# Gate columns in sixteen half visits by seven products, with the weight differences on DVE in the first half

## The diff under test

All 2048 gate columns now go through sixteen half visits: eight visits of 256 columns over the first half of the contraction (four chunks each), whose sums go to a scratch in HBM (`gate_p`), and eight over the second half, which load them back, add, scale, apply the sigmoid and store. Half visits 0, 1 and 8 are plain (four blocks, eight three-matmul products a chunk), the other thirteen by seven products. The plain ones cover the time in which the input sums of their half are built: four for the first half during visits 0 and 1, four for the second during 7 and 8, in the same buffers. DVE makes the weight blocks' differences for half visits 2 to 7, with three operations in place of four, GpSimd for 9 to 15. The sixth token group is gone, so the last token group's normalisation runs beside the rotary key and half visit 0. PSUM banks go round in a list; the stores of the gates move from GpSimd's queue to SyncE's.

```diff
-NGV = 6
+NGV = 8
+GPV = CPG // 2
+NHV = 2 * NGV
-NG = 4
-GORDER = ((4, 5, 6, 0, 1, 2, 3, 7),) + (tuple(range(CPG)),) * (NGV - 1)
+NG = GPV
+GATE_PLAIN = (0, 1, NGV)
...
+                if i == 2 and NGV - 1 <= visit < NHV - 1:
+                    load_partial(visit + 1)
+                if i == 2 and NGV + 1 <= visit < NHV:
+                    store_gates(visit - 1)
...
+            for n in range(CH_GATE, CH_MEM):
+                if gate_unit(n)[0] <= NGV:
+                    continue
+                parts = w_raw[:, n % RAW, 0:896].rearrange("p (i n) -> p i n", n=P)
+                t1, w22, w21, t2, t4 = (parts[:, i, :] for i in (0, 3, 4, 5, 6))
+                pool.wait_ge(w_loaded[n % RAW], 16 * (n // RAW + 1))
+                steps.did(g.tensor_tensor(parts[:, 0:3:2, :], parts[:, 2:4, :], parts[:, 1:3, :], ALU.subtract))
+                steps.settle()
+                steps.did(g.tensor_tensor(t2, w22, t1, ALU.subtract))
+                steps.settle()
+                g.tensor_tensor(t4, w21, t2, ALU.subtract).then_inc(z_made, 1)
...
+            def build(u):
+
+                j, x = u % GPV, x_tmp[u]
+                if u == 1:
+                    dve.wait_ge(t_stored, 16 * NPOST)
+                if u in (2, 3):
+                    dve.wait_ge(g_low, gate_built("turn", u - 1))
+                if u == 3:
+                    dve.wait_ge(kr_saved, 16)
+                if u >= GPV:
+                    dve.wait_ge(w_used, CH_GATE + (NGV - 1) * GPV + j + 1)
+                do(v.tensor_tensor(x[:], h_hi[:, 2 * u:2 * u + 2, :].bitcast(F32), h_lo[:, 2 * u:2 * u + 2, :].bitcast(F32),
+                                   ALU.add))
+                x11, x21, x12, x22 = (x[:, k, half * HALF:(half + 1) * HALF] for k in range(2) for half in range(2))
+                s1, s2, s4 = (gs[j][:, i, :] for i in range(3))
                 do(v.tensor_tensor(s1, x21, x22, ALU.add))
                 do(v.tensor_tensor(s2, s1, x11, ALU.subtract))
+                do(v.tensor_tensor(s4, x12, s2, ALU.subtract))
+                v.tensor_tensor(x12, x11, x21, ALU.subtract).then_inc(g_sums, 1)
...
             def gate_z(n):
 
-                if not is_gate(n) or gate_pair(n) >= NG:
+                if not by_products(gate_unit(n)[0]) or gate_unit(n)[0] > NGV:
                     return
...
+                do(v.tensor_tensor(parts[:, 0:3:2, :], parts[:, 2:4, :], parts[:, 1:3, :], ALU.subtract))
+                do(v.tensor_tensor(t2, w22, t1, ALU.subtract))
+                v.tensor_tensor(t4, w21, t2, ALU.subtract).then_inc(z_made, 1)
...
+            def gate_first(visit):
+
+                y = gate_y(visit)
+                dve.wait_ge(p1_kept, kept_before[visit] + 1)
+                dve.wait_ge(gp_loaded[visit % 2], 32 * ((visit - NGV) // 2 + 1))
+                gate_drain(visit, y[:, 0, :], P1, y[:, 0, :])
+                gate_drain(visit, g_part[:, 0, :], P6, g_part[:, 0, :])
+
+            def gate_second(visit):
+
+                at_, y = drained_before[visit], gate_y(visit)
+                a_, b_ = g_part[:, 0, :], g_part[:, 1, :]
+                dve.wait_ge(drained, at_ + D_P6)
+                gate_drain(visit, b_, P5, a_)
+                gate_drain(visit, a_, P7, a_)
+                dve.wait_ge(drained, at_ + D_P5)
+                steps.did(v.tensor_tensor(y[:, 1, :], b_, y[:, 1, :], ALU.add))
+                gate_drain(visit, b_, P7, b_)
+                gate_drain(visit, y[:, 0, :], P2, y[:, 0, :])
                 steps.settle()
+                gate_drain(visit, y[:, 1, :], P3, y[:, 1, :])
+
+            def gate_third(visit):
+
+                at_, y = drained_before[visit], gate_y(visit)
+                dve.wait_ge(drained, at_ + D_P7_AGAIN)
+                steps.did(v.tensor_tensor(y[:, 2, :], g_part[:, 0, :], y[:, 2, :], ALU.add))
+                v.tensor_tensor(y[:, 3, :], g_part[:, 1, :], y[:, 3, :], ALU.add).then_inc(drained, 1)
+                steps.settle()
+                gate_drain(visit, y[:, 2, :], P4, y[:, 2, :])
...
+            low_kr(CH_KR + 1)
+            todo = post(G_MQ)
+            todo[0]()
             low(CH_GATE)
+            for step in todo[1:-1]:
+                step()
             for n in range(CH_GATE, CH_MEM):
                 visit, i = gate_unit(n)
+                if i == GPV - 1 and by_products(visit) and visit >= NGV:
+                    gate_first(visit)
+                if i == 0 and visit == NGV + 1:
+                    gate_plain(NGV)
                 low(n + 1)
+                if i == GPV - 1 and by_products(visit):
+                    if visit < NGV:
+                        partial_sums(visit)
+                    else:
+                        gate_second(visit)
+                if i == 0 and visit >= 1 and by_products(visit - 1):
+                    if visit <= NGV:
+                        partial_end(visit - 1)
+                    else:
+                        gate_third(visit - 1)
+                if n == CH_GATE:
+                    todo[-1]()
+                if visit == 0 and i in (1, 2):
+                    build(i - 1)
...
+                if visit == NGV - 1 and i in (1, 2):
+                    build(3 + i)
+                if visit == NGV:
+                    if i == 0:
+                        build(6)
+                        sums_low(4)
+                    elif i == 1:
+                        build(7)
+                        sums_low(5)
...
+                if visit > NGV and i == 0:
+                    gate_scales(visit - 1)
+                if visit > NGV and i == 2:
+                    gate_times(visit - 1)
+                if visit == NHV - 1:
+                    memory_low(i)
                 if n + 2 < CH_MEM:
                     gate_z(n + 2)
```

More of the change, by code:

```diff
@@ L364, in layer @@
         g_stored = [sem(f"g_stored{q}") for q in range(4)]
+        gp_loaded = [sem(f"gp_loaded{i}") for i in range(2)]
         kr_saved, kr_loaded = sem("kr_saved"), sem("kr_loaded")
@@ L423, in gate_pair, with by_products @@
         def gate_pair(n):
[L425 to L430, removed]
-        def gate_blocks_to(n):
[L434 to L442, removed]
+            visit, i = gate_unit(n)
+            return visit // NGV * GPV + i
+        def by_products(visit):
+            return visit not in GATE_PLAIN
@@ new lines, in gate_columns, with gate_outputs @@
+        def gate_columns(n):
+            return slice(0, 896) if by_products(gate_unit(n)[0]) else slice(P, 5 * P)
+        def gate_blocks_to(n):
+            return sum(by_products(gate_unit(m)[0]) for m in range(CH_GATE, n + 1))
+        def gate_outputs(visit):
+            return PRODUCTS if by_products(visit) else tuple(range(4))
+        kept_before, summed_before, drained_before = [0], [0], [0]
+        for visit in range(NHV):
+            kept, drains = (1, (7, 9)[visit // NGV]) if by_products(visit) else ((4, 0), (0, 4))[visit // NGV]
+            kept_before.append(kept_before[-1] + kept)
+            drained_before.append(drained_before[-1] + drains)
+            summed_before.append(summed_before[-1] + len(gate_outputs(visit)) - 1)
@@ new lines, in layer, with gate_summed, gate_freed @@
+        G_KEPT, O_SUMMED, O_DRAINED = kept_before[NHV], summed_before[NHV], drained_before[NHV]
+        def gate_summed(visit, p):
+            return summed_before[visit] + p + 1
+        GD_FIRST = {P6: 1, P5: 2, P7: 4, P2: 5, P3: 6, P4: 7}
+        GD_FIRST_STORED = (5, 6, 7, 3)
+        def gate_freed(visit, p):
+            if visit < NGV and (p == P1 or not by_products(visit)):
+                return p1_kept, kept_before[visit] + p + 1
+            if not by_products(visit):
+                return drained, drained_before[visit] + p + 1
+            return drained, drained_before[visit] + (GD_FIRST if visit < NGV else FREED)[p]
@@ new lines, in layer @@
+        gate_bank, bank_wait = {}, {}
+        free = [(b, (acc_free, TT * NGROUP)) for b in (4, 5, 6, 7, 2, 3)] + [(b, (kr_raw, 1)) for b in (0, 1)]
+        for visit in range(NHV):
+            for p in gate_outputs(visit):
+                gate_bank[visit, p], bank_wait[visit, p] = free.pop(0)
+            free += [(gate_bank[visit, p], gate_freed(visit, p)) for p in gate_outputs(visit)]
+        gate_store, stores = {}, [0, 0, 0, 0]
+        for visit in range(NHV):
+            last = visit == NHV - 1
+            for q in range(4 if visit < NGV or last else 2):
+                slot = (4 * visit + q) % 3 if visit < 2 else q
+                stores[slot] += 16
+                gate_store[visit, q] = g_stored[slot], stores[slot]
@@ L444, in z_landed, with gate_built @@
+        def gate_built(kind, u):
+            return G_BUILDS.index((kind, u)) + 1
+        gate_y = lambda visit: gy_even if visit >= NGV and visit % 2 == 0 else gy
         def z_landed(c):
@@ L454, in unit @@
             return c // OPV // NCOL * OPV + c % OPV
[L456 to L459, removed]
         def drained_to(visit, p):
```

(209 more changed lines are left out.)

388 lines of the change are left out of this document (161 added, 227 removed).

## The program it belongs to

```python
h = rms_norm(x, g_in)
proj = h @ w_in
(a_q, a_k, a_v, a_gate, b_cq, b_ckv, b_kr, b_gate, m_q, m_gate) = jnp.split(proj, points, axis=-1)
...
out_a = swa_sink_attention(qa, ka, va, a_sinks) * jax.nn.silu(a_gate)
...
out_b = mla_attention(qb_nope, qb_rope, kb_nope, kb_rope, vb) * jax.nn.silu(b_gate)
...
out_m = memory_cross_attention(qm, km, vm) * jax.nn.silu(m_gate)
mixed = jnp.concatenate([out_a, out_b, out_m], axis=-1)
return x + mixed @ w_o
```

## Baseline

| what | before |
|---|---|
| median of 3 runs | 1450.16 us (1446.52 to 1450.61) |
| profiled execution: time, span | 1448.77 us, 1446.5 us |
| TensorE matmul busy | 1416.9 us (98%), 7026 matmuls |
| TensorE weight load | 1170.8 us (81%) |
| DVE busy | 848.2 us (59%) |
| ScalarE busy | 525.8 us (36%) |
| GpSimd busy | 273.5 us (19%) |
| TensorE share of the chain that ended last | 83% |
| granted TensorE clock, mean | 0.997 |

### Its profile

How to read it: one execution, slowest core, us unless ns; L and a number is a source line. 1 busy time by engine, 2 the same in 40 slices (tenths; PEclk the granted TensorE clock), 3 DMA queues, 4 the chain that set the end, 5 groups by cost and what they waited for, 6 DMA issues and landing times.

```text
span 1446.5 us, 18335 instructions
## 1 busy us (share of the span) xinstructions
PE 1416.9 (98%) x7026; PEld 1170.8 (81%) x7026; DVE 848.2 (59%) x1271; ACT 525.8 (36%) x932; POOL 273.5 (19%) x300
## 2 busy tenths in 40 slices
PE   9999999999999999999999999889999999999998
PEld 8888888888888877888888887756889788877887
DVE  3433241261534547654555958898788877796666
ACT  4560220313013222222224645797558522232221
POOL 1001000200201010000001114210002255454443
PEclk9999999999999999999999999999999999999999
DMA  9531231112121221222228622442003245554445
GB/s 348 233 107 59 102 103 57 43 44 101 58 101 58 102 81 58 80 80 81 70 62 333 198 77 77 110 142 85 1 26 100 66 167 168 175 167 153 158 158 166
DMA packets 66488, 164.76 MB, mean 114 GB/s; under 512 B 7504, under 2 KB 11600, under 8 KB 65136
## 3 DMA queue, kind: packets, MB, share of 16 engines
q1 hardware_dynamic: 55456, 119.04, 25.5%
q0 software_dynamic: 10816, 44.73, 8.5%
q10 hardware_dynamic: 144, 0.02, 0.0%
HBM read 126.53 MB, written 37.23 MB: 113 GB/s over the span
## 4 chain that ended last, share of the span: by engine, by line
PE 83%; DVE 7%; ACT 6%; issue 2%; POOL 1%; DMA 1%; ACTq 0%; DVEq 0%
PE ps L1950 24%; PE ps L1952 24%; PE ps L1951 24%; ACT a_p L1026 3%; PE ps L2240 2%; PE ps L2201 2%; PE ps L2221 1%; PE ps L2207 1%; DVE z_lo L1822 1%; PE ps L2246 1%; ACT b_pT L1045 1%; DVE ss L1644 1%; PE ps L2204 0%; DVE mixed_lo L1818 0%; DMA z<-in_w_out 0%
## 5 line engine op out<-in xcount | busy, mean ns | idle before, releaser
L771 ACT ACTIVATE w_hi<-w_raw 128x1024 fp32r<-128x1024 f32 (+2 forms) x97 | 89.9, 927 | 461.9 <-PE ps L1952 427.0
L1950 PE MATMUL ps<-w_hi,h_hi 128*128 128x512 f32 x640 | 249.0, 389 | 0.2 <-DVE h_lo L1210 0.2
L1951 PE MATMUL ps<-w_lo,h_hi 128*128 128x512 f32 x640 | 249.0, 389 | 0.0
L1952 PE MATMUL ps<-w_hi,h_lo 128*128 128x512 f32 x640 | 249.0, 389 | 0.0
L1192 DVE TENSOR_TENSOR w_lo<-w_raw,w_hi 128x1024 fp32r<-128x1024 f32 x47 | 57.6, 1225 | 281.8 <-ACT w_hi L771 281.6
L1950 PE MATMUL ps<-h_hi,w_hi 128*128 128x512 f32 x416 | 162.4, 390 | 0.5 <-DVE w_rlo L1184 0.5
L1951 PE MATMUL ps<-h_lo,w_hi 128*128 128x512 f32 x416 | 161.9, 389 | 0.0
L1950 PEld LDWEIGHTS ps<-w_hi,h_hi 128*128 128x128 f32 x640 | 120.1, 188 | 25.5 <-issue 0.4
L1952 PEld LDWEIGHTS ps<-w_hi,h_lo 128*128 128x128 f32 x640 | 120.1, 188 | 24.9
L1951 PEld LDWEIGHTS ps<-w_lo,h_hi 128*128 128x128 f32 x640 | 120.1, 188 | 24.8
L1108 ACT ACTIVATE z_hi<-z 128x896 fp32r<-128x896 f32 x64 | 61.1, 954 | 217.5 <-POOL z L752 177.3
(11 more groups left out here) (336 smaller groups left out, 2801.2 us busy)
## 6 DMA issues: line engine op xcount, KB each, us to landing
w_raw<-in_w SPq DMA_DIRECT2D x65, 512.0 KB, 3.5
z<-in_w_out SPq DMA_DIRECT2D x64, 256.0 KB, 2.6
w_raw<-in_w_gate SPq DMA_DIRECT2D x48, 256.0 KB, 2.6
x_nat<-in_x POOLq DMA_DIRECT2D x8, 1024.0 KB, 8.4
gate_s<-gy POOLq DMA_DIRECT2D x32, 256.0 KB, 2.8
xq<-in_xT SPq DMA_DIRECT2D x32, 256.0 KB, 3.4
y_s<-xq SPq DMA_DIRECT2D x32, 256.0 KB, 2.1
xq<-y_s SPq DMA_DIRECT2D x32, 256.0 KB, 3.4
```

The lines of the kernel that those rows point to most:

```text
L771: a.activation(w_hi[:, n % SPLIT, 0:wide], w_raw[:, n % RAW, 0:wide], ACT.Copy).then_inc(hi_ready, 1)
L1950: mm(out, a_hi, b_hi, start=start, stop=False)
L1951: mm(out, a_hi, b_lo, start=False, stop=False)
L1952: return mm(out, a_lo, b_hi, start=False, stop=stop)
```

## Expected

The prediction took TensorE as the bound where the change acts, as long as DVE keeps up. Saving 19.0 us and adding waits of 6, 5, 6 and 5 us gave +3 us, 1453 us, range 1439 to 1467.

## Measured

The kernel now needs 4.2% more time.

The changed kernel takes 1510.04 us (median of 5 runs, 1508.28 to 1512.43), beside 1449.65 us (5 runs too, 1446.52 to 1450.61): the ratio is 1.0422, 95% interval 1.0407 to 1.0437. It is 60.4 us slower.

The account below looks back on a forecast made before the run.

Parts of the forecast that it names:

- 84 matmuls fewer, 19.0 us: In the gates, 512-column matmuls fall from 1464 to 1380, which saves 19.0 us if DVE keeps up.
- About 1 us of waiting in each half visit of the second half, 6 us in all: Second-half visits by products: some 17.5 us of DVE work, bunched at turns, nearly fills 19.0 us; waits total 6 us.
- Four builds at the switch, 5 us: At the switch between halves, four builds and their low parts crowd into three visits, about 5 us beyond one chunk's lookahead.
- The building at the first plain half visits, 6 us: At the first plain visits, the same building, now behind the last group's normalisation, costs some 6 us.
- The memory tokens' low parts in the last half visit, 5 us: In the last visit, DVE has the memory tokens' low parts on top of its drains, costing 5 us.
- Half of the waits vanish, 1440 us: Strongest way to the other side: DVE's bunches fit into one chunk's slack, half the waits vanish, time 1440 us.

## Looking back

### Why the prediction was wrong

The forecast was 1453 us, from 19.0 us saved and 22 us of waits; measured were 1510.0 us. The main cause of the miss is one that the prediction's sum did not contain: the order in which SyncE issues transfers. The change moves the gates' stores from GpSimd's queue to SyncE's, adds loads of partial sums there, and puts both ahead of the next load of weights. In the second half of the contraction the weights thus waited for DVE's products of the half visit before (18.3 us of waits in four turns), and then landed behind 2 MB, in 7.7 to 8.8 us at four turns in a row, where they had taken 2.6. With these transfers moved behind the weights, and nothing else changed, the kernel took 1480.3 us instead of 1510.0: 29.8 of the 57 us by which the forecast missed. With only the loaded bytes cut from 1 MB to 128 KB in six half visits it took 1489.0 us. With the transfers moved, the places that the prediction named still lost 46.4 us (14.1 + 8.0 + 9.5 + 14.8, below) where it had 22; these 24 us are most of the other 27.

Point by point:

- "84 matmuls fewer, 19.0 us": right. The count fell by 84, and in the 100 us in which DVE makes the differences of the first half TensorE was busy for 99.9 us. So having DVE make them cost next to nothing there.
- "About 1 us of waiting in each half visit of the second half, 6 us in all": this step failed. It counted DVE's busy time against TensorE's and left out the path of the weights. A half visit took 26.4 to 27.9 us instead of 19.0; the whole stretch lost 57.2 us, with the last half visit. After the transfers were moved, a half visit still took 20.9 us, 1.9 lost (9.5 us in 100), and 19.5 when DVE's scalings were narrowed to 32 of 512 columns besides. So the mechanism that the prediction named is there, at twice the size, and the larger part was another. DVE's work itself was priced well: with the transfers moved DVE was busy for 81.9 of 100 us, 17.1 us a half visit, where the prediction had 17.5 (its own items add up to 17.2).
- "Four builds at the switch, 5 us": right in kind, mis-sized, 8.2 us lost (8.0 with the transfers moved).
- "The building at the first plain half visits, 6 us": right in kind, mis-sized, 14.1 us, with the transfers moved or not. The chain there runs from the last group's normalisation through its store of 9.0 us, for which the second build waits. The longest wait, 5.8 us, comes later, behind the fourth build. Making the high part ahead of the copies there left a wait of 7.2 us almost at the same place and gained nothing (1479.4 against 1480.3 us).
- "The memory tokens' low parts in the last half visit, 5 us": too small. With the transfers moved, the 50 us that hold it lost 14.8 us (156 matmuls of 221.5). The largest piece, 6.1 us, is the first memory chunk's wait for a drain of the last half visit. Spreading GpSimd's loads of the memory tokens gave 3.2 us back in the trace, and 1.1 us, not clear of noise, in the timed runs. How the rest is shared is not shown.
- "Half of the waits vanish, 1440 us", the way to the other side: half of 22 us would have given 1442, and no run came near it.

Part of the 57.2 us lost in the second half is the clock. After TensorE had stood for 4 to 5 us at a turn, its matmuls came every 0.43 us for 3 to 6 us, the lower of its two levels, where 0.2257 is the pace at the upper: at one turn 14 matmuls x 0.2 us, about 2.8 us. With the moved transfers the clock from 675 to 775 us was 1.00 throughout. The Trainium skill, TensorE: Matmul & The Clock Gate, Part 1 (The HAM clock gate), states that half rate is the default state and that activity releases it; the trace agrees, with these two paces.

GpSimd was not the pace, but it is not free: in the changed kernel its difference of 128 columns took 0.46 us where DVE was idle and up to 1.33 us beside it. DVE's low part of 896 columns took 1.09 us alone and, in the kernel with the transfers moved, 1.56 us beside GpSimd. The Trainium skill, SBUF — State Buffer, SBUF: two separate sides, says that the pair of ports that the two engines share goes to one instruction at a time when a DVE instruction has two inputs in SBUF and GpSimd's reads SBUF, as is so here; these durations agree with it, but do not show which engine blocked the other.

### What to carry to other kernels

When a change moves transfers to another queue, write down that queue's order and ask of each load that the bound engine needs: which wait and how many bytes stand ahead of it? Busy shares of the engines don't answer that; the queue's own waits and the time from issue to landing do. And a wait put down to the last helper (here DVE's low part, 47.5 us) is to be followed up the chain before that helper is blamed.

### What the runs showed that was not expected

- A load of 256 KB that lands in 2.6 to 2.7 us with the queue free took 7.7 to 8.8 us behind 2 MB on the same queue, and 4.3 to 4.9 us behind 1.1 MB.
- Another order of ScalarE's work changed the name on a wait and not the wait: with the high part ahead of the copies, 7.2 us for a copy stood almost where 5.8 us for a low part had stood, both behind DVE's fourth build, and the time stayed.
- With the transfers moved, three of GpSimd's four load issues of 512 KB took 2.3 us, and the fourth came 5.4 us later, with the differences of the next chunk behind it. The trace names nothing that it waited for.
